# Expert selection per token tile, slots found by one-hot products, and half of the modulation moved to the end of the scan stage

## The chip, the core and the metric

The kernel runs on one core of a Trainium2 chip, as one launch. The metric is the device time of that core in microseconds, from the first to the last instruction with what lies around them; smaller is better.

## The reference

One encoder layer on 2048 tokens of width 1024: a modulated norm, a mixer (a gated linear recurrence on one half, a chunked gated linear attention on the other), a projection, a second modulated norm and a mixture of experts. Cut to what the change touches:

```python
mod = silu(c) @ ada_w + ada_b                     # 1024 -> 6 * 1024
sh_mix, sc_mix, g_mix, sh_ffn, sc_ffn, g_ffn = split(mod, 6)
h = rms_norm(x, norm_mix_w) * (1 + sc_mix) + sh_mix
x = x + g_mix * hybrid_mixer(h, ...)
h = rms_norm(x, norm_ffn_w) * (1 + sc_ffn) + sh_ffn
g_logits = h @ wg_r + bg_r                        # 4 groups; the best one is taken
e_logits = h @ we_r + be_r                        # 32 experts; best 2 of the group's 8
w_tok = softmax(g_logits)[best] * softmax(top_v)
# the 4096 (token, expert) pairs are sorted by expert into rows padded to 128 per expert:
dest = pstart[e] + rank within the expert
tok_buf[dest] = token                             # row -> token
y_buf = (silu(xb @ w_gate[e]) * (xb @ w_up[e])) @ w_down[e]     # per block of 128 rows
x = x + g_ffn * (y_buf rows of each token, times w_tok)
out = rms_norm(x, final_norm_w)
```

## The kernel before

Every stage is a block of its own: each engine has its own list of instructions, order between engines comes from semaphores, and a barrier of all engines stands between two stages. Nothing is scheduled; the order on an engine is the order in the code. The stages:

- **Modulation** (`phase_modulate`). `ada_w` (25 MB) comes in 12 chunks of 512 columns through three buffers; SyncE's queue loads them (L140), each as soon as TensorE has used the chunk three before (L292, or L296 and L298 for the gates). Chunks 0 to 3 are shift and scale of the mixer, 4 and 5 its gate, 6 to 9 shift and scale of the feed-forward half, 10 and 11 its gate. Then x is handled in four blocks of 512 tokens: ScalarE squares it and takes the root, VectorE makes 1/root (L245) and scales x (L251), TensorE transposes, ScalarE and VectorE apply shift and scale (L197, L258), ScalarE rounds to fp32r (L202, L207), GpSimd takes the remainder (L168) and stores each of the 32 slices of 512 KB to HBM (`hh`, L171), with four buffers between. GpSimd also loads x, the third and fourth block behind the first slice of the first and second block, on the same queue. After block i, TensorE computes chunks 4+2i and 5+2i (`modulation(n)`) and VectorE copies them out (`chunk_out(n)`, L226, L228).
- **Inputs and scans** (`mix_lru_inputs`, `mix_scans`). In the last part of `mix_scans` (s = TAIL) the recurrence is over: TensorE makes 12 units of the projection (`stream_unit`, L970, 24 matmuls each; units 0 to 3 with `w_fb`, 4 to 7 with `w_v`, 8 to 11 again with `w_fb`), whose weights SyncE's queue loads into the two buffers (L669 for `w_v`). VectorE does three last state updates.
- **Chunks** (`mix_chunks`): linear attention in 16 chunks.
- **Output** (`phase_output`): 16 tiles of 128 tokens through the projection and the norm. TensorE makes the 36 routing logits of a tile (L1802), VectorE only copies them out (L1756).
- **Route** (`phase_route`). VectorE works on all 16 tiles at once in a long chain of small dependent instructions (the best group, the best two experts by max and max_index, weights, one-hot rows `oh`, running sums `pre`, L1905 to L1944), TensorE counts (L1984 to L1987), and VectorE makes from the counts the first row of each expert, each pair's row `dest` and the table of windows (L1950 to L1978).
- **Experts** (`phase_experts`). GpSimd scatters the token numbers into a list in HBM (`slot_tok`) with 32 indirect DMAs of 128 numbers each (L2114), waits for all, reads 128 of them back (L2093) and gathers those rows of x (L2099) for the first window of 128 rows. TensorE transposes them (L2256), VectorE and ScalarE apply shift and scale, and up to 63 windows follow (48 in this execution), each with 48 matmuls for gate and up (L2285) and 24 for down (L2270). Weights are split into two fp32r parts by ScalarE (L2139), VectorE (L2200, gate and up) and GpSimd (L2107, down), for a new expert only; their raw pieces come in one buffer per piece, on SyncE's queue.
- **Combine** (`phase_combine`): the two expert rows of each token are gathered and added.

The pattern that decides where the gather may start is

```python
for i in range(TOK_TILES):
    for k in range(2):
        pool.indirect_dma_start(t["slot_tok"], ..., g["token"][:, i:i + 1], None).then_inc(scattered, 16)
pool.wait_ge(scattered, 16 * 2 * TOK_TILES)
fetch(0, 0)
gather(0, 0, 0)
```

## Time and profile before

| | us |
|---|---|
| median of 3 runs | 2749.37 (2747.3 to 2754.95) |
| the profiled execution, whole time | 2742.26 |
| its span, first to last instruction | 2740.1 |
| TensorE busy in it | 2275.9 (83%) |
| VectorE, ScalarE, GpSimd busy | 1494.5, 1157.4, 1124.8 |
| mean granted TensorE clock | 0.904 of 2.4 GHz |

The profile is one execution. A row of its timeline gives start, duration, engine, line, operation, output and inputs with their shapes, how many instructions are merged in it, and in brackets the idle time of that engine before it and what ended that. PE is TensorE (PEld its weight loads), DVE VectorE, ACT ScalarE, POOL GpSimd, and an engine with a q (SPq, POOLq) its queue of DMA issues and register work. A matmul of plain fp32 shows as two records, one of fp32r as one.

### The profile page before, as it was taken

What the parts mean: (1) busy time and instruction counts of PE and PEld (TensorE: products, weight loads), DVE (VectorE), ACT (ScalarE), POOL (GpSimd) and SP (SyncE); (2) the same over time, 40 slices, a digit from 0 to 9 for tenths busy, and PEclk for the clock granted to TensorE, in tenths of its full rate; (3) what the DMA queues carried; (4) which work ended last, traced back from release to release, by engine and by line L of the source; (5) the groups of instructions that cost most, each with busy time, mean ns of one, the idle gap of its engine ahead of it and who ended that gap; (6) DMA issues with size and microseconds to landing.
All of it is one profiled execution on the core that took longest, in us unless ns stands there. A gap on an engine that the chain in (4) does not pass through costs nothing. (4 is left out here: it accounts for less than half of the span.)

```text
span 2740.1 us, 38664 instructions
## 1 busy us (share of the span) xinstructions
PE 2275.9 (83%) x11447; PEld 1784.9 (65%) x11448; DVE 1494.5 (55%) x1827; ACT 1157.4 (42%) x1602; POOL 1124.8 (41%) x976
## 2 busy tenths in 40 slices
PE   6789968988969999985799922999999999999920
PEld 2258846666858787875688812777877877777720
DVE  1221125766158777787222251856657676677739
ACT  1422226666134444443111112654556465566524
POOL 1531221111056666666222224543454345454545
PEclk9889989999989999987899956999999999999965
DMA  8956833433667878643334324677667687788648
GB/s 297 355 213 232 288 140 140 156 135 125 241 214 248 289 252 298 211 163 139 118 133 140 110 70 123 248 281 277 227 255 253 248 319 279 272 291 289 254 156 350
DMA packets 320474, 604.71 MB, mean 221 GB/s; under 512 B 21983, under 2 KB 144983, under 8 KB 314858
## 3 DMA queue, kind: packets, MB, share of 16 engines
q1 hardware_dynamic: 278458, 449.07, 47.4%
q0 software_dynamic: 32688, 120.68, 11.8%
q10 hardware_dynamic: 9216, 33.56, 3.0%
q8 instruction: 59, 0.97, 0.1%
q14 instruction: 53, 0.43, 0.0%
HBM read 456.38 MB, written 146.85 MB: 220 GB/s over the span
## 5 line engine op out<-in xcount | busy, mean ns | idle before, releaser
L2139 ACT ACTIVATE e_w_hi<-e_raw 128x2048 fp32r<-128x2048 f32 x192 | 358.3, 1909 | 158.9 <-issue 62.0
L2200 DVE TENSOR_TENSOR e_w_lo<-e_raw,e_w_hi 128x2048 fp32r<-128x2048 f32 x128 | 363.6, 2878 | 105.1 <-ACT e_w_hi L2139 104.8
L2107 POOL TENSOR_TENSOR e_w_lo<-e_raw,e_w_hi 128x2048 fp32r<-128x2048 f32 x64 | 328.2, 5149 | 136.2 <-ACT e_w_hi L2139 129.8
L1613 PE MATMUL fill_ps<-h_slice,fill_w 128*128 128x512 f32 x864 | 229.1, 413 | 0.0
L1185 POOL TENSOR_TENSOR keys<-keys,blocks 128x256 f32<-128x256 f32 x160 | 140.2, 896 | 146.7 <-PE h_bank L1550 127.8
L1613 PEld LDWEIGHTS fill_ps<-h_slice,fill_w 128*128 128x128 f32 x864 | 161.6, 195 | 42.3 <-issue 1.5
L2285 PE MATMUL e_gate_ps<-e_w_hi,e_x_hi 128*128 128x512 f32 x384 | 162.3, 423 | 16.6 <-issue 12.9
L1550 PE MATMUL h_bank<-queries,keys 64*128 64x128 f32 x1536 | 119.4, 298 | 45.8 <-DVE score L1442 23.7
L2285 PE MATMUL e_gate_ps<-e_w_lo,e_x_hi 128*128 128x512 f32 x384 | 154.4, 402 | 0.0
L2285 PE MATMUL e_up_ps<-e_w_lo,e_x_hi 128*128 128x512 f32 x384 | 154.3, 402 | 0.0
L2285 PE MATMUL e_up_ps<-e_w_hi,e_x_hi 128*128 128x512 f32 x384 | 154.2, 402 | 0.0
L2285 PE MATMUL e_gate_ps<-e_w_hi,e_x_lo 128*128 128x512 f32 x384 | 154.0, 401 | 0.0
L2285 PE MATMUL e_up_ps<-e_w_hi,e_x_lo 128*128 128x512 f32 x384 | 153.9, 401 | 0.0
L1442 DVE COPY_PREDICATED score<-masks,h_bank 128x512 f32<-128x512 int32 x224 | 151.7, 731 | 0.5
L2093 POOL DMA_DIRECT2D e_idx<-slot_tok x50 | 28.4, 567 | 301.0 <-DMA e_xrow<-xh,e_idx 296.9
L1550 PEld LDWEIGHTS h_bank<-queries,keys 64*128 64x128 f32 x1536 | 100.8, 199 | 66.9 <-issue 62.3
L2270 PE MATMUL e_y_ps<-e_w_hi,e_p_hi 128*128 128x512 f32 x384 | 121.7, 398 | 16.6 <-POOL e_w_lo L2107 16.6
L1185 DVE TENSOR_TENSOR queries<-queries,blocks 128x256 f32<-128x256 f32 x160 | 105.8, 701 | 47.2 <-PE h_bank L1550 45.8
L2270 PE MATMUL e_y_ps<-e_w_hi,e_p_lo 128*128 128x512 f32 x384 | 121.6, 398 | 0.0
L2270 PE MATMUL e_y_ps<-e_w_lo,e_p_hi 128*128 128x512 f32 x384 | 121.4, 397 | 0.0
L958 PE MATMUL s_bank<-h_slice,w_fb 128*128 128x512 f32 x384 | 96.2, 408 | 25.9 <-SPq L68 25.7
L2099 POOL DMA_INDIRECT e_xrow<-xh,e_idx x49 | 84.1, 1717 | 81.2 <-DMA e_idx<-slot_tok 72.0
(350 smaller groups left out, 4975.0 us busy)
## 6 DMA issues: line engine op xcount, KB each, us to landing
e_raw<-in_expert_w_gate SPq DMA_DIRECT2D x128, 512.0 KB, 6.3
e_raw<-in_expert_w_up SPq DMA_DIRECT2D x128, 512.0 KB, 7.9
e_raw<-in_expert_w_down SPq DMA_DIRECT2D x64, 1024.0 KB, 6.7
h_slice<-hh SPq DMA_DIRECT2D x80, 512.0 KB, 5.1
fill_w<-w SPq DMA_DIRECT2D x36, 1024.0 KB, 6.9
ada<-in_ada_w SPq DMA_DIRECT2D x12, 2048.0 KB, 13.8
ybuf<-e_y ACTq DMA_DIRECT2D x48, 512.0 KB, 6.9
hh<-h_st POOLq DMA_DIRECT2D x32, 512.0 KB, 6.8
```

The lines of the kernel that those rows point to most:

```text
L958: mm = pe.matmul(proj_ps[m][:], wfb[:, k, a, m * P:(m + 1) * P], hs[:, k, b, :], start=(k == 0 and a == 0 and b == 0), stop=(k == KD - 1 a ...
L1185: last = eng.tensor_tensor(target(at_level(tiles, l + 1), l, bit, 0), source(at_level(tiles, l), l, bit, 0), factors(r, l, bit, queries), ...
L1442: ins = dve.copy_predicated(score[r][:, two * CT:(two + 1) * CT, :], masks[:, l, :].unsqueeze(1).to_broadcast([P, CT, P]), bank[2 * ((l + ...
L1550: mm = pe.matmul(bank[2 * ((l + 1) % 2) + half][:, j * P:(j + 1) * P], at_level(keys_at, l)[at, 0, j, :], at_level(queries_at, l)[at, 0, j ...
L1613: mm = pe.matmul(fill_ps[u % 2][:], f_w[u % 3][:, k, a, :], hs[:, k, b, :], start=(k == 0 and term == 0), stop=(k == KD - 1 and term == 2))
L2093: pool.dma_start(idx[r][:], t["slot_tok"][ds(v * P, P), :]).then_inc(idx_in[r], 16)
L2099: pool.indirect_dma_start(xrow[r][:], None, t["xh"], bass.IndirectOffsetOnAxis(ap=idx[r][:], axis=0)).then_inc(x_in[r], 16)
L2107: pool.tensor_tensor(w_lo[p][:], raw[p][:], w_hi[p][:].bitcast(F32), ALU.subtract).then_inc(lo_done[p], 1)
L2139: nc.scalar.activation(w_hi[p][:], raw[p][:], ACT.Copy).then_inc(hi_done[p], 1)
L2200: dve.tensor_tensor(w_lo[p][:], raw[p][:], w_hi[p][:].bitcast(F32), ALU.subtract).then_inc(lo_done[p], 1)
L2270: mm = pe.matmul(y_ps[:, h * BANK:(h + 1) * BANK], a[:, kk, :], b[p][:, k, h * BANK:(h + 1) * BANK], start=(kk == 0 and a is p_hi and b is ...
L2285: mm = pe.matmul(out[:], a[r][:, kk, :], b[p][:, k, h * BANK:(h + 1) * BANK], start=(kk == 0 and a is x_hi and b is w_hi), stop=(kk == KD ...
```

## The change

Three edits.

1. **Modulation.** Chunks 6 to 11 of `ada_w` leave the first stage. The gate bias of the feed-forward half goes into `gates[:, 1, :]` there by two small matmuls. The six chunks are done in the last part of `mix_scans`: GpSimd's queue loads each as two halves of 1 MB into the free buffers of the recurrence, VectorE sums the 8 rows per partition with the condition as scalar (`ada_parts`), TensorE sums over partitions and replicates with one matmul of ones (`replicate`), VectorE takes the diagonal or adds to the gate (`ada_finish`).
2. **Selection by tile.** In the output stage VectorE follows each tile's logits with the whole selection for that tile, in 12 dependent steps, up to the one-hot rows and the running sum. The route stage begins with the counting matmuls. The weights are computed after the table of windows.
3. **Slots by one-hot products.** Each pair's row is split into low 7 bits (`low`) and the rest (`high`). In the experts stage VectorE makes one-hot matrices of both (128 and 64 wide), GpSimd multiplies the high one by the token number, and 32 fp32 matmuls give, in one PSUM bank, the token of each row; VectorE copies it to `slots`. The list in HBM, its clearing, the scatter and the reads back are gone; `fetch` is a copy of a column. SyncE's queue waits for `slots_done` before it loads the down weights of window 0, since their raw buffers hold the low one-hot matrices.

```diff
-            rounds(sp, ADA_CHUNKS // 3, ada_chunks)
+            rounds(sp, ADA_EARLY // 3, ada_chunks)
...
+            def late_ada(n):
+                for half in range(2):
+                    b = n % 2 * 2 + half
+                    if n >= 2:
+                        pool.wait_ge(ada_used[b], n // 2)
+                    pool.dma_start(ada_half[b], ...).then_inc(ada_in[b], 16)
...
+                for j in range(KD):
...
+                    if j == 0:
+                        ins = dve.tensor_scalar(part(n), w, g["cond"][:, 0:1], None, ALU.mult)
+                    else:
+                        ins = dve.scalar_tensor_tensor(out=part(n), in0=w, scalar=g["cond"][:, j:j + 1], in1=part(n),
+                                                       op0=ALU.mult, op1=ALU.add)
...
+            def replicate(n):
+                pe.wait_ge(ada_sum, n + 1)
+                if n >= 2:
+                    pe.wait_ge(ada_out, n - 1)
+                pe.matmul(gate_ps[n % 2][:], g["ones"][:], part(n), start=True, stop=True).then_inc(ada_rep, 1)
...
                         stream_unit(u)
+                        if u >= 5:
+                            replicate(u - 5)
...
+                        if k in (1, 3, 5):
+                            replicate(3 + k // 2)
...
             def logits(n):
                 dve.wait_ge(rt_mm, n + 1)
+                dve.tensor_copy(g8[:, 0:N_GROUPS], rt_ps[:, 0:N_GROUPS])
+                dve.tensor_copy(g["logits"][:, at, :], rt_ps[:, 0:ROUTES].unsqueeze(1)).then_inc(lg, 1)
+                c.link(dve.max(gm8[:], g8[:]))
+                c.link(dve.max_index(gi8[:], gm8[:], g8[:]))
...
+                c.link(dve.tensor_tensor(line(g["pre"][:, ds(n + 1, 1), :]), line(g["pre"][:, at, :]), line(g["both"][:, at, :]), ALU.add))
...
             def body(w, r, i):
+                if not at_least(w, 1):
+                    q.wait_ge(slots_done, 1)
                 load(w, range(GU, PIECES))
...
-                pool.dma_start(idx[r][:], t["slot_tok"][ds(v * P, P), :]).then_inc(idx_in[r], 16)
+                pool.tensor_copy(idx[r][:], slots[:, ds(v, 1)]).then_inc(idx_in[r], 1)
...
+            for k in range(2):
+                dve.tensor_tensor(high_hot[k], iota128[:, 0:HEAD]..., bcast_inner(g["high"][:, k, :], HEAD), ALU.is_equal).then_inc(high_set, 1)
+            for k in range(2):
+                dve.tensor_tensor(low_hot[k], iota128[:]..., bcast_inner(g["low"][:, k, :], P), ALU.is_equal).then_inc(low_set, 1)
+            dve.wait_ge(slot_mm, 1)
+            dve.tensor_copy(slots[:, 0:HEAD], y_ps[:, 0:HEAD]).then_inc(slots_done, 1)
             split(0, range(GU))
...
+            for k in range(2):
+                pe.wait_ge(low_set, k + 1)
+                pe.wait_ge(high_tok, k + 1)
+                for i in range(TOK_TILES):
+                    mm = pe.matmul(y_ps[:, 0:HEAD], low_hot[k][:, i, :], high_hot[k][:, i, :], ...)
+            mm.then_inc(slot_mm, 1)
```

TensorE in the modulation stage, from the first transposes of x (`xn`) to the end of the stage, before:

```order
L323 MATMUL m_bank<-ident,xn 128x128 x32
L292 MATMUL m_bank<-ada,cond 1x512 x16
L323 MATMUL m_bank<-ident,xn 128x128 x32
L308 MATMUL m_bank<-ones,lines 128x1 x16
L296 MATMUL m_bank<-ada,cond_rep 128x512 x8
L298 MATMUL m_bank<-lines,ones 128x512
L296 MATMUL m_bank<-ada,cond_rep 128x512 x8
L298 MATMUL m_bank<-lines,ones 128x512
```

These are the last two blocks of x and the chunks around them. The same engine, from the first block to the end of the stage, in the changed kernel:

```order
7 L325 MATMUL m_bank<-ident,xn 128x128 x32
8 L298 MATMUL m_bank<-ada,cond_rep 128x512 x8
9 L300 MATMUL m_bank<-lines,ones 128x512
10 L298 MATMUL m_bank<-ada,cond_rep 128x512 x8
11 L300 MATMUL m_bank<-lines,ones 128x512
12 L325 MATMUL m_bank<-ident,xn 128x128 x96
```

Behind the first block only chunks 4 and 5 are left; the transposes of the other three blocks follow with nothing between.

TensorE at the end of `mix_scans`, units 4 to 11, before (`ident` turns keys, `a_ktok` is a state product):

```order
91 L970 MATMUL s_bank<-h_slice,w_v 128x512 x24
92 L1010 MATMUL s_bank<-ident,a_k 128x128 x4
93 L970 MATMUL s_bank<-h_slice,w_v 128x512 x24
94 L1019 MATMUL s_bank<-v_tile,a_ktok 128x128 x4
95 L970 MATMUL s_bank<-h_slice,w_v 128x512 x48
96 L970 MATMUL s_bank<-h_slice,w_fb 128x512 x96
```

The same place in the changed kernel (`ones` is the replicating matmul):

```order
85 L1055 MATMUL s_bank<-h_slice,w_v 128x512 x24
86 L1113 MATMUL s_bank<-lru_o,ones 128x512
87 L1104 MATMUL s_bank<-v_tile,a_ktok 128x128 x4
88 L1055 MATMUL s_bank<-h_slice,w_v 128x512 x24
89 L1113 MATMUL s_bank<-lru_o,ones 128x512
90 L1055 MATMUL s_bank<-h_slice,w_v 128x512 x24
91 L1113 MATMUL s_bank<-lru_o,ones 128x512
92 L1055 MATMUL s_bank<-h_slice,w_fb 128x512 x24
93 L1113 MATMUL s_bank<-lru_o,ones 128x512
94 L1055 MATMUL s_bank<-h_slice,w_fb 128x512 x24
95 L1113 MATMUL s_bank<-lru_o,ones 128x512
```

Six matmuls stand between the units, each behind a wait for VectorE's sum, and the units behind them wait with them.

GpSimd from the end of the route stage to the first gathers, before:

```order
510 L1891 DMA slot_tok<-zero_i 128x66
511 L1845 UNCONDITIONAL_BRANCH
512 L67 ISA
513 L2089 UNCONDITIONAL_BRANCH
514 L2114 DMA slot_tok<-token,dest 8448x1 x32
515 L2093 DMA e_idx<-slot_tok 128x1
516 L2099 DMA e_xrow<-xh,e_idx 128x1024
```

And in the changed kernel (`e_xt` and `e_y` hold the high one-hot matrices):

```order
523 L2202 MEMSET e_slots 128x2
524 L2203 IOTA iota 128x128
525 L2204 IOTA token 128x16
526 L2208 TENSOR_TENSOR e_xt<-e_xt,token 128x1024
527 L2208 TENSOR_TENSOR e_y<-e_y,token 128x1024
528 L2183 COPY e_idx<-e_slots 128x1
529 L2189 DMA e_xrow<-xh,e_idx 128x1024
```

The 32 scatters are gone, and two products of 128x1024 and a copy stand before the first gather.

## Rows read from the trace of the kernel before

**Rows 1.** Busy time by stretches: length, each engine (instructions), granted clock, DMA share, GB/s:

```profile
1589.00:1692.00 103.00, 6.02 (x14) 3.42 (x14) 40.72 (x163) 11.53 (x12) 42.04 (x46) 0.50 0.40 108
1692.00:2642.00 950.00, 892.82 (x4032) 717.80 (x4032) 616.15 (x557) 532.85 (x573) 437.53 (x159) 0.98 0.70 254
```

**Rows 2.** Timeline, the end of the modulation stage, GpSimd and VectorE:

```profile
157.65 0.55 POOL L171 DMA_DIRECT2D hh<-h_st  x1 [0.30 <-POOL h_st L168]
...
167.76 0.69 DVE L228 COPY gates<-m_bank 128x512 f32<-128x512 f32 x1 [7.42 <-PE m_bank L298]
```

**Rows 3.** Timeline, blocks of x in the modulation stage, ScalarE, GpSimd, VectorE:

```profile
74.66 0.63 ACT L207 ACTIVATE h_st<-h_raw 128x512 fp32r<-128x512 f32 x1 [8.19 <-DMA hh<-h_st]
...
117.52 1.26 POOL L168 TENSOR_TENSOR h_st<-h_raw,h_st 128x512 fp32r<-128x512 f32 x1 [7.59 <-ACT h_st L202]
...
128.92 0.63 ACT L207 ACTIVATE h_st<-h_raw 128x512 fp32r<-128x512 f32 x1 [1.93 <-DMA hh<-h_st]
...
135.31 0.15 DVE L245 RECIPROCAL rstd<-std 128x4 f32<-128x4 f32 x1
```

**Rows 4.** Tile w_v at the end of the scan stage: its use and its load:

```profile
L970 PE MATMUL s_bank<-h_slice,w_v x96: 392/394/483, 710.9 to 734.4; 128*128 128x512 f32 x96
L669 SPq DMA_DIRECT2D w_v<-w x1: 1267/1267/1267, 688.0 to 688.0; - x1
...
DMA to landing us min/median/max: 16.4/16.4/16.4
```

**Rows 5.** Busy time by stretches, while w_v lands (DMA share 1.06, GB/s last):

```profile
690.00:700.00 10.00, 10.00 (x51) 8.28 (x50) 3.72 (x11) 1.68 (x3) 2.30 (x3) 1.00 1.06 382
```

**Rows 6.** Timeline: 8 plain fp32 matmuls; 512 elements on VectorE; the last four units:

```profile
159.53 7.13 PE L296 MATMUL m_bank<-ada,cond_rep 128*128 128x512 f32 x16
...
691.81 0.68 DVE L904 TENSOR_TENSOR a_decayed<-s_ring,a_p 128x512 f32<-128x512 f32 x1
...
734.68 22.56 PE L970 MATMUL s_bank<-h_slice,w_fb 128*128 128x512 f32 x96
```

**Rows 7.** Timeline of VectorE in the output stage, one tile:

```profile
1453.53 0.19 DVE L1756 COPY logits<-rt_ps 128x36 f32 x1
...
1458.67 1.28 DVE L1765 SCALAR_TENSOR_TENSOR x<-lru_ps,stat,x_row 128x1024 f32<-128x1024 f32 x1 [4.89 <-PE lru_ps L1811]
1464.85 1.22 DVE L1769 TENSOR_TENSOR x<-x,hg_ps 128x1024 f32<-128x1024 f32 x1 [4.89 <-PE hg_ps L1811]
```

**Rows 8.** Timeline of VectorE in the route stage:

```profile
1588.71 0.19 DVE L1756 COPY logits<-rt_ps 128x36 f32<-128x36 f32 x1 [7.27 <-PE rt_ps L1803]
...
1606.18 3.58 DVE L1944 TENSOR_TENSOR pre<-pre,both 128x32 f32<-128x32 f32 x16
...
1613.91 0.69 DVE L1950 TENSOR_TENSOR over<-cnt_ps,iotaJ 128x512 f32<-128x512 f32 x1 [4.14 <-PE cnt_ps L1987]
...
1626.70 0.28 DVE L1978 CAST window<-table 1x264 int32<-1x264 f32 x1
```

**Rows 9.** Timeline of GpSimd and TensorE from the first scatter to the first expert matmuls:

```profile
1628.45 1.06 POOL L2114 DMA_INDIRECT slot_tok<-token,dest  x1 [35.95 <-POOLq L68]
...
1682.20 0.99 POOL L2099 DMA_INDIRECT e_xrow<-xh,e_idx  x1 [2.58 <-DMA e_idx<-slot_tok]
...
1686.69 1.57 PEld L2256 LDWEIGHTS e_xt_ps<-ident,e_xrow 128*128 128x128 f32 x8 [72.95 <-DMA e_xrow<-xh,e_idx]
...
1692.34 0.77 PE L2285 MATMUL e_gate_ps<-e_w_hi,e_x_hi 128*128 128x512 f32 x1 [3.68 <-DVE e_x_lo L2217]
...
1696.68 0.40 PE L2285 MATMUL e_gate_ps<-e_w_hi,e_x_lo 128*128 128x512 f32 x1
```

**Rows 10.** Timeline, prices: small fp32 matmuls at either clock, and a split on VectorE:

```profile
1262.52 2.00 PE L1581 MATMUL h_bank<-b_v,score 128*128 128x64 f32 x16
...
1584.47 3.63 PE L1802 MATMUL rt_ps<-wrs,xh_t 128*128 128x36 f32 x16 [1.11 <-ACT xh_t L1732]
...
1639.30 2.29 DVE L2200 TENSOR_TENSOR e_w_lo<-e_raw,e_w_hi 128x2048 fp32r<-128x2048 f32 x1 [0.47 <-ACT e_w_hi L2139]
```

More of the change, by code:

```diff
@@ L34 @@
 ADA_CHUNKS = 6 * D // BANK
+ADA_EARLY = ADA_CHUNKS // 2
 SURE = ASSIGN // P
+PICKS = 12
 W_EXPERT, W_NEW, W_COUNT, W_BEFORE = range(4)
@@ L279, in _ @@
                           start=True, stop=True).then_inc(fin_ps, 1)
+            for q in range(2):
+                pe.wait_ge(cols_sb, q + 2)
+                pe.matmul(bank[5 + q][:], g["ones"][HEAD:HEAD + 1, :], bias_row[:, D + q * BANK:D + (q + 1) * BANK],
+                          start=True, stop=True).then_inc(fin_ps, 1)
             pe.wait_ge(rep_done, 1)
@@ L342, in persistent2 @@
     g["logits"] = sb("logits", [P, TOK_TILES, ROUTES])
[L343 to L345 removed]
+    g["window"] = sb("window", [1, 4, WINDOWS + 3], I32)
+    part = lambda n: g["cols"][:, n * 2 * TOK_TILES:(n + 1) * 2 * TOK_TILES].rearrange("p (k t) -> p k t", k=2)
+    g["low"], g["high"] = part(0), part(1)
+    g["weight"] = [part(2)[:, k, :] for k in range(2)]
+    g["dest"] = [part(3)[:, k, :].bitcast(U32) for k in range(2)]
 def persistent3(nc, ctx, g):
     sb = lambda n, s, d=F32: ctx.enter_context(nc.sbuf_tensor(n, s, d))
[L350 removed]
+    T_ = TOK_TILES
+    g["gm"], g["em"] = sb("gm", [P, T_, 1]), sb("em", [P, T_, 2])
+    g["iota32"] = sb("iota32", [P, EXPERTS])
+    g["oh"] = [sb(f"oh{k}", [P, T_, EXPERTS]) for k in range(2)]
+    g["both"] = sb("both", [P, T_, EXPERTS])
+    g["pre"] = sb("pre", [P, T_ + 1, EXPERTS])
 def pos(value):
@@ L1941, in _ @@
-            c.link(last)
-            c.link(dve.tensor_tensor(both[:], oh[0][:], oh[1][:], ALU.add))
-            for i in range(T_):
-                ins = dve.tensor_tensor(pre[:, i + 1, :], pre[:, i, :], both[:, i, :], ALU.add)
-                if i < T_ - 1:
-                    c.link(ins)
-                else:
-                    ins.then_inc(both_done, 1)
+            dve.tensor_tensor(ge_[:], lg[:, :, 0:N_GROUPS], bcast_inner(g["gm"][:, :, 0], N_GROUPS), ALU.subtract).then_inc(gexp, 1)
@@ L2297, in body @@
                 tr.then_inc(at_mm, 1)
+            for k in range(2):
+                pe.wait_ge(low_set, k + 1)
+                pe.wait_ge(high_tok, k + 1)
+                for i in range(TOK_TILES):
+                    mm = pe.matmul(y_ps[:, 0:HEAD], low_hot[k][:, i, :], high_hot[k][:, i, :],
+                                   start=(k == 0 and i == 0), stop=(k == 1 and i == TOK_TILES - 1))
+            mm.then_inc(slot_mm, 1)
             turn(0, 0, 0)
```

253 lines of the change are left out of this document (155 added, 98 removed).

## The prediction

> **What bounds the kernel now.** I read the busy time by stretches first, then the timeline of the places that the edits touch. The expert stage is TensorE's: 892.8 of 950 us busy at a clock of 0.98 [rows 1]. Between the last logits and the first expert matmul, 103 us pass in which TensorE works 6 and the clock falls to 0.50 [rows 1]. This gap is a chain: VectorE's small steps up to the running sum at 1609.8, the count on TensorE, the table until 1627.0 [rows 8], then scatters, waits and the read back, from 1628.45 until the gather's issue at 1682.20, its landing at 1686.69 and the first expert matmul at 1692.34 [rows 9]. The modulation stage ends with VectorE's copy of the last chunk at 168.45, while GpSimd issued its last store at 157.65 [rows 2]. The end of the scan stage is TensorE's: the last four units run without a gap until 757.24 [rows 6]. In the output stage VectorE waits twice per tile, 4.89 us each [rows 7].
>
> **Modulation stage.** Six chunks leave. The first four come before x as now, and chunks 4 and 5 stand behind block 0 as now, so block 0 starts when it does now. What then sets the end is the chain of x: ScalarE, GpSimd's subtraction and store, ScalarE's squares of the next block, VectorE's reciprocal. The third block is nearly undisturbed: from GpSimd's first subtraction at 117.52 to the next reciprocal at 135.31, 17.8 us, of which about 1.3 was VectorE behind a chunk's copy; with 5.7 from a reciprocal to GpSimd's next start, a block takes about 22.3 [rows 3]. In the first block ScalarE waits 8.19 us for a store to land [rows 3]: that store stands behind a load of x on one queue, so most of this wait stays; one like it is in the second block. I reckon 1.6 us less in block 0, 3.8 in block 1, 1.3 in block 2: the last store issues at 151.0 instead of 157.65 and lands some 4 us later, so the stage ends near 155 instead of 168.45: **-13.5 us**. If no block gets shorter it is -7; if all run at 22.3, -17.
>
> The bias matmuls added at the start take two more pairs of matmul and copy, about 3.4 us, before the first chunk of `ada_w` has landed: nothing.
>
> **End of the scans.** Eight plain fp32 matmuls take 7.13 us [rows 6], so the six replications cost 6 x 0.89 = 5.3 us on TensorE, which bounds there. VectorE sums a chunk in 8 steps of about 0.72 (0.68 for 512 elements [rows 6] and a link), folds it in 1.5, 7.1 in all, beside the 6.5 us that TensorE needs for 24 matmuls and one replication. It starts the third chunk some 5 us ahead of TensorE's need, and loses 0.6 per chunk, so the cover holds; if it is gone, a few us are late. The 12.6 MB of loads are new traffic. `w_v`, 4.2 MB, is issued at 688.0 and lands 16.4 us after its issue, with first use at 710.9 [rows 4], so it has about 5 us to spare, and the engines are full while it lands (share 1.06, 382 GB/s [rows 5]). GpSimd issues 4 MB of the new loads at the same time. If both move side by side, some 8.5 MB pass before `w_v` is there, 24 us at the pace of its landing: 1.6 late; if `w_v` went first, nothing; if last, 5 late. I take 2. The Trainium skill ("DMA: Bandwidth & Descriptors", Queues, rings and completion order) says that each DMA engine goes round between queues packet by packet, which is the side by side case; an order by issue would give 0. Together **+7.5 us**, bounds +5 and +15 (both weight loads late by 5).
>
> **Selection by tile.** 17 instructions for a tile in 12 dependent steps. The nearest rows are the same operations in the route stage and the running sum, 16 dependent steps in 3.58 us, 0.22 each [rows 8]. Steps of a pair (max_index, one-hot) cost 0.3, so a tile takes about 3 us, and 4 to 5 with address arithmetic in the loop. VectorE waits 4.89 us right behind the logits and 4.89 again before its next work [rows 7], and nobody waits for it in between but for the accumulator, which TensorE needs a whole product later: 9.8 us of cover, cost 0. For the last tile nothing covers it: +3.0, counted below.
>
> **Gap, in steps.** Last logits done at 1588.90 [rows 8]; selection of the last tile 3.0; barrier 1.4 (now 1.47 from the table's end to the first scatter [rows 8, 9]); count matmul 1.1; `over` to `start` 2.1; wait for the 512-wide counting matmuls, now behind the small one, 1.3; `pos` and both `dest` 4.0; `low` and `high` 1.1; table 6.8; weights 1.2; barrier 1.5. These sum to 23.5, where now it is 39.6 until the first scatter. Of them the table and `dest` are as now [rows 8]. Then: index row 0.4; two one-hots of 1024 (1.2 each) and one of 2048 (2.29 [rows 10]) until the products may start, 4.8; 32 products of 64 columns; copy 0.4; four splits of gate and up on VectorE, now behind the copy and so on the path, 4 x 2.35 = 9.4; shift, scale and split of x, 3.6. The gather runs beside the splits: 0.5 + 4.5 [rows 9] + 2.0 for the transposes, under 9.4.
>
> The products: at the higher level (2.4 GHz) 8 such matmuls took 2.00 us, so 32 take 8.0; at the lower 8 of 36 columns took 3.63, so 14.5 [rows 10]. TensorE has idled before and starts at the lower of its two levels, 1.2 GHz, as in the gap now [rows 1]; the first expert matmul takes 0.77, one 4.3 us later 0.40 [rows 9]. I take 4 us slow and the rest fast, 9.7.
>
> 23.5 + 0.4 + 4.8 + 9.7 + 0.4 + 9.4 + 3.6 = 51.8, against 1692.34 - 1588.90 = 103.4 now: **-51.6 us**, bounds -45 (products slow, tails of a few steps longer) and -56.
>
> **Expert stage.** GpSimd's read back per window becomes a copy; GpSimd is not what TensorE waits for there, so 0. The down weights of window 0 are now issued only with `slots_done`, 12 us ahead of the first expert matmul, and needed as parts some 25 us after it: landing 8, ScalarE 3.8 and GpSimd 10 leave about 15 us.
>
> **Sum.** -13.5 + 7.5 - 51.6 = -57.6. The profiled execution took 2742.26 us, its span 2740.1: 2684.7. That execution lies 7.1 under the median of the runs shown; a median should lie as far over again, 2691.8. I forecast **2691 us**.
>
> **Rivals.**
> - *Little from the modulation stage, much lost at the scans' end.* If the stores of the x chain are as slow as now, the first gives 7; if both weight loads are late, the second costs 15: -7 + 15 - 51.6 = -43.6, about 2706. For it: the 8.19 us wait is on the chain's own queue. Against: the fourth block's pace. 0.13.
> - *The expert stage gives part back.* Now its weights have 60 us to arrive; then 12. If loads of the first new experts came over 15 us late, TensorE would wait for them: up to 10 us, 2701. Against: 254 GB/s on average in the stage [rows 1] where 382 are shown [rows 5]. 0.08.
> - *Slower: VectorE paces the output stage.* The cover is 9.8 us per tile; above it each us costs 16. At 17 instructions the point is 0.58 us each. At 1 us each, as dynamic addresses might make them, 16 x (17 - 9.8) = 115 us are lost: 2691 + 115 = 2806. It outweighs the gain of 57.6 from 0.8 us each. Rows show 0.15 to 0.2 for such instructions, and 0.19 for the one copy with a dynamic address [rows 7]. 0.03.
> - *The scatter's time only moves.* If something else, a barrier or the first weights, held the expert stage, the gap would shrink by the selection alone, about 15 us: 2691 + 36 = 2727. Against: the first splits ran at 1639.30, 53 us ahead of TensorE [rows 10]. 0.04.
> - *As forecast*, 2680 to 2700: 0.72.
>
> About 0.3%, 8 us, is what a measurement of this kernel can tell from no change; all rivals but one lie beyond it on the faster side. **Faster 0.96, same 0.01, slower 0.03.** The range takes in the first two rivals and the bounds of the products and of the modulation stage: 2677 to 2707.
>
> **What would show it.** In the changed profile: the modulation stage's end near 155 with a store last; w_v's first matmul at 711 to 716 and the last unit's end near 765 (less what the first stage gave); no wait of TensorE in the output stage; from the last logits to the first expert matmul about 52 us, with the products in 8 to 15; the expert stage as long as now, 946 us from its first matmul. A long idle time in front of the replications, or before the first down products, would make the forecast wrong, and so would tiles of more than 15 to 16.5 us in the output stage.

## The result: 40 us faster, 18 us short of the forecast

| | before | after |
|---|---|---|
| median of 3 runs, us | 2749.37 | 2709.09 (2708.93 to 2712.31) |
| profiled execution, us | 2742.26 | 2712.31 (span 2710.5) |
| TensorE, VectorE busy, us | 2275.9, 1494.5 | 2255.8, 1564.5 |

The ratio is 0.986, 95% interval 0.9837 to 0.9883. The forecast was 2691 with a range of 2677 to 2707: the sign was right, the time lies 2 us outside the range.

To see where the rest went I cut the span at first instructions that both kernels have: the first matmul of `mix_lru_inputs`; of the last part of `mix_scans` (the tail); of `mix_chunks`; of the output stage; the copy of the last logits; the first expert matmul; the first instruction of the combine stage. Each kernel was profiled twice more later (e13 to e16 below), so the table gives the mean of three profiles and their values.

| stretch, us | before | after | difference | forecast |
|---|---|---|---|---|
| modulation stage | 179.7 (180.1, 177.8, 181.3) | 172.4 (171.8, 173.9, 171.4) | -7.4 | -13.5 |
| inputs and scans | 505.9 | 504.8 | -1.1 | 0 |
| tail of the scans | 89.3 (89.5, 89.3, 89.3) | 102.6 (102.5, 102.8, 102.5) | +13.2 | +7.5 |
| chunks | 555.5 (553.1, 553.6, 559.9) | 561.3 (563.4, 557.0, 563.6) | +5.8 | 0 |
| output to last logits | 261.4 (260.3, 263.4, 260.4) | 263.8 (262.8, 265.6, 262.9) | +2.4 | 0 |
| gap to first expert matmul | 107.9 (103.6, 107.7, 112.5) | 62.1 (62.1, 62.0, 62.1) | -45.9 | -51.6 |
| experts | 955.0 (950.9, 958.0, 956.1) | 947.2 (945.9, 946.3, 949.4) | -7.8 | 0 |
| combine, end | 96.3 | 98.5 | +2.2 | 0 |

The differences sum to -38.6, close to the -40.3 of the medians. The profiled execution that the forecast rests on was the quickest of the three of the kernel before: in the gap it waited least for the scattered list to land (GpSimd 4.1 us before its read back; 8.9 and 13.7 in the other two, which is most of the spread of the gap before).

**The modulation stage after**, timeline of ScalarE (its waits for `hh` stores in the first two blocks) and GpSimd (last store, first load of the next stage); compare [rows 2, 3]:

```profile
75.85 0.63 ACT L209 ACTIVATE h_st<-h_raw 128x512 fp32r<-128x512 f32 x1 [8.69 <-DMA hh<-h_st]
...
102.66 0.63 ACT L209 ACTIVATE h_st<-h_raw 128x512 fp32r<-128x512 f32 x1 [8.14 <-DMA hh<-h_st]
...
155.07 0.57 POOL L173 DMA_DIRECT2D hh<-h_st  x1 [0.30 <-POOL h_st L170]
162.65 1.45 POOL L463 DMA_DIRECT2D w_raw<-in_w_in  x2 [7.01 <-POOLq L70]
```

Both 8 us waits are still there; the last store goes out 2.6 us earlier than in [rows 2], not 6.7, and 7.6 us pass from it to the next stage's first load, where I had counted 4 and a barrier of 1.4.

**The tail after**, timeline of ScalarE and TensorE, and the time from issue to landing of the stores of `lru_r` to `tiles` (700 to 730 us):

```profile
713.31 1.02 PE L1113 MATMUL s_bank<-lru_o,ones 128*128 128x512 f32 x2
...
718.18 0.60 ACT L838 ACTIVATE lru_r<-s_bank 128x512 f32<-128x512 f32 x1 [16.60 <-DMA tiles<-lru_r]
718.68 0.59 ACT L797 ACTIVATE a_ktok<-s_bank 128x512 f32<-128x512 f32 x1
719.37 2.04 PE L1104 MATMUL s_bank<-v_tile,a_ktok 128*128 128x128 f32 x8 [5.04 <-issue]
...
721.07 7.49 PE L1055 MATMUL s_bank<-h_slice,w_v 128*128 128x512 f32 x24
...
DMA to landing us min/median/max: 12.1/14.0/15.6
```

The kernel before at the same place: ScalarE's copy and TensorE's 8 matmuls, which wait for no store, and the landing of the same stores (700 to 740 us):

```profile
716.75 0.60 ACT L805 ACTIVATE lru_r<-s_bank 128x512 f32<-128x512 f32 x1 [5.90 <-PE s_bank L970]
...
722.58 1.05 PE L1019 MATMUL s_bank<-v_tile,a_ktok 128*128 128x128 f32 x8
...
DMA to landing us min/median/max: 2.3/4.1/6.1
```

ScalarE may not reuse a quarter of `R` until its store has landed. It waited 16.6 us for one, its next copy (`a_ktok`) was late, and TensorE stood for 5.04 us and ran the next 8 matmuls and a unit at the lower clock (2.04 us where the ones before took 1.05, 7.49 where a unit takes 5.85). 5.0 + 1.0 + 1.6 makes 7.7 unrounded, and in these two profiles 13.0 - 7.7 = 5.3 is left for the six replications. Two things make the store late: it is issued 29.5 us behind the start of the tail instead of 26.7, since a state update on VectorE, for which SyncE's queue waits, now stands behind the first chunk's sum; and it takes 12 us and more to land. `w_v` took 19.8 us to land instead of 16.4 and was not late: its first matmul stands 25.1 us behind the first of the tail, as before.

**One tile of the output stage after**, VectorE from the copy of the logits to its two waits, against [rows 7]:

```profile
1468.28 0.15 DVE L1864 COPY pick_g<-rt_ps 128x4 f32<-128x4 f32 x1
...
1472.55 0.19 DVE L1887 TENSOR_TENSOR pre<-pre,both  x1 [0.16 <-DVE both L1886]
1472.86 0.16 DVE L1892 RECIPROCAL stat<-stat 128x1 f32<-128x1 f32 x1
1473.46 1.28 DVE L1897 SCALAR_TENSOR_TENSOR x<-lru_ps,stat,x_row 128x1024 f32<-128x1024 f32 x1 [0.43 <-PE lru_ps L1943]
1479.65 1.22 DVE L1901 TENSOR_TENSOR x<-x,hg_ps 128x1024 f32<-128x1024 f32 x1 [4.91 <-PE hg_ps L1943]
```

The selection takes 4.5 us and eats the first wait (4.89 before, 0.43 now); the second stands. TensorE waits for none of it.

**The gap after**, timeline; `e_xt`, `e_y` and `e_raw` hold the one-hot matrices (L2324 high, L2327 low), L2208 is GpSimd's product with the token number, L2405 the slot products, L2330 the copy to `slots`:

```profile
1605.23 0.18 DVE L1865 COPY logits<-rt_ps 128x36 f32<-128x36 f32 x1
...
1628.90 0.24 POOL L2203 IOTA iota<- 128x128 f32 x1
...
1630.55 2.74 POOL L2208 TENSOR_TENSOR e_xt<-e_xt,token 128x1024 f32<-128x1024 f32 x1 [1.32 <-DVE e_xt L2324]
...
1631.45 7.90 DVE L2327 TENSOR_TENSOR e_raw<-iota,cols 128x2048 f32<-128x2048 f32 x2
...
1633.26 3.94 POOL L2208 TENSOR_TENSOR e_y<-e_y,token 128x1024 f32<-128x1024 f32 x1
...
1635.49 7.09 PE L2405 MATMUL e_y_ps<-e_xt,e_raw 128*128 128x64 f32 x32 [21.04 <-DVE e_raw L2327]
...
1642.38 7.03 PE L2405 MATMUL e_y_ps<-e_y,e_raw 128*128 128x64 f32 x32
...
1649.59 8.89 DVE L2293 TENSOR_TENSOR e_w_lo<-e_raw,e_w_hi 128x2048 fp32r<-128x2048 f32 x4
1649.74 2.18 POOL L2183 COPY e_idx<-e_slots 128x1 int32<-128x1 int32 x1 [12.54 <-DVE e_slots L2330]
...
1652.86 2.18 POOL L2189 DMA_INDIRECT e_xrow<-xh,e_idx  x1 [0.94 <-POOL e_idx L2183]
...
1661.64 1.97 PE L2358 MATMUL e_xt_ps<-ident,e_xrow 128*128 128x128 f32 x8 [12.23 <-DMA e_xrow<-xh,e_idx]
...
1667.29 0.77 PE L2387 MATMUL e_gate_ps<-e_w_hi,e_x_hi 128*128 128x512 f32 x1 [3.68 <-DVE e_x_lo L2310]
```

Up to GpSimd's first work at 1628.9 the steps sum to the forecast (23.5 us). Then three are longer: the low one-hots take 3.98 us each, not 2.29, beside GpSimd's multiplications; the products take 13.9, not 9.7; and the gather's rows come 12 us behind the slots, not 5. The first of these looks like turns: GpSimd's two products end at 1633.29 and 1637.20, VectorE's two one-hots at 1635.4 and 1639.4, so that about 2.2 and 1.8 us pass from one engine's end to the other's. No run here takes GpSimd's products away, so this is read from one stretch and not tested.

### The profile page after: what moved, and what is told of

Its sections match the earlier page's. It is cut to its first block and busy times, and to the rows that moved or that the text cites. A ratio compares the mean times of both kernels' runs of the same rounds, so it can differ in the third digit from the quotient of the medians.

```text
span 2710.5 us, 39035 instructions
## 1 busy us (share of the span) xinstructions
PE 2255.8 (83%) x11395; PEld 1793.2 (66%) x11396; DVE 1564.5 (58%) x2057; ACT 1157.8 (43%) x1602; POOL 1119.9 (41%) x958
## 3 DMA queue, kind: packets, MB, share of 16 engines
q0 software_dynamic: 33296, 133.18, 13.2%
## 5 line engine op out<-in xcount | busy, mean ns | idle before, releaser
L2197 POOL TENSOR_TENSOR e_w_lo<-e_raw,e_w_hi 128x2048 fp32r<-128x2048 f32 x64 | 321.4, 5043 | 187.9 <-ACT e_w_hi L2232 175.8
L2183 POOL COPY e_idx<-e_slots 128x1 int32 (+1 forms) x50 | 34.5, 690 | 298.0 <-DMA e_xrow<-xh,e_idx 285.5
L571 PE MATMUL p_bank<-h_slice,w_x 128*128 128x512 f32 x384 | 91.8, 400 | 29.9 <-DVE w_x L524 29.9
```

The costliest lines, as they stand in the source:

```text
L571: mm = pe.matmul(bank[(first + m) % 8][:], w[v][:, k, a, m * P:(m + 1) * P], hs[:, k, b, :], start=(k == 0 and a == 0 and b == 0), stop=(k ...
L2183: pool.tensor_copy(idx[r][:], slots[:, ds(v, 1)]).then_inc(idx_in[r], 1)
L2197: pool.tensor_tensor(w_lo[p][:], raw[p][:], w_hi[p][:].bitcast(F32), ALU.subtract).then_inc(lo_done[p], 1)
```

## The experiments

"Before" is a run of the kernel before on the same chip, and ratios are to it. Between executions the chunk stage alone differs by some 7 us, so single terms are read from the stretches.

### Edit 1: what it gains and loses (e1, e5, e6, e7, e9)

**e1**: `phase_modulate` and `mix_scans` of the kernel before, the rest as changed.

```diff
-            rounds(sp, ADA_EARLY // 3, ada_chunks)
+            rounds(sp, ADA_CHUNKS // 3, ada_chunks)
```

> The changed kernel with edit 1 undone: all twelve chunks of ada_w in the first stage, nothing late in the scans. Theory A (from the two traces): edit 1 gained 7 to 8 us in the first stage and lost 12.9 at the end of the scans, so undoing it starts the chunk stage 3.7 us earlier, at 765.6 instead of 769.3; the 10 us by which the chunk stage was longer in the one profiled execution are chance and have nothing to do with the edit: total 2705. Theory B: the longer chunk stage belongs to edit 1 as well: total 2695. The prediction's own terms (-13.5 and +7.5) would give 2715.

Measured: 2701.55 us, ratio 0.9815 (0.9789 to 0.984). Tail 89.7; the chunk stage starts at 776.3, where the changed kernel's three profiles have 779.0, 781.1 and 779.1. Edit 1 costs 3 to 5 us instead of giving 6 (one profile of e1 against three).

**e5**: the loads of x for the third and fourth block on another queue.

```diff
+            for i in (2, 3):
+                sp.wait_ge(xn_done, i - 1)
+                sp.wait_ge(sq_done, i - 1)
+                sp.dma_start(xg[i % 2][:], ...).then_inc(x_late[i % 2], 16)
...
-                    if k == 0 and i < 2:
-                        load(i + 2)
```

> The changed kernel with the loads of the third and fourth block of x on SyncE's queue, behind its last chunk of ada_w, instead of behind the first hh store on GpSimd's queue. In the changed kernel ScalarE waits 8.69 and 8.14 us for hh stores in the first two blocks, and the next stage's first weight load is issued at 162.65. Theory A: these stores wait in GpSimd's queue behind the 2 MB of x; moved away, both blocks take the 22 us of the undisturbed ones, the next stage starts near 153, and the total is 2699. Theory B: it is the amount in flight, not the queue: the stores stay about as slow, the start moves by 2 us at most, total 2707.

Timeline of e5, ScalarE's longest wait for a store in the second block (in the first it is 3.05), and the next stage's first load:

```profile
93.64 0.63 ACT L208 ACTIVATE h_st<-h_raw 128x512 fp32r<-128x512 f32 x1 [2.90 <-DMA hh<-h_st]
...
155.97 1.45 POOL L467 DMA_DIRECT2D w_raw<-in_w_in  x2 [6.86 <-POOLq L70]
```

The 8 us waits are gone, and the stage ends 6.7 us earlier (155.97 against 162.65): theory A, at two thirds of its size. The total does not show it clear of noise (2711.59, ratio 0.9823, 0.9791 to 0.9856, which overlaps the 0.9837 to 0.9883 of the changed kernel): chunk stage 564.3 and experts 949.3 in its profile.

**e6**: e1 plus the late loads, which nobody reads. **e7**: the changed kernel with `update(work[1][0])` ahead of `ada_parts(0)`.

> The kernel of e1 (modulation early) with only the twelve late loads of ada_w added in the scans, issued by GpSimd where the changed kernel has them; nothing reads them, VectorE and TensorE do no late work. From the first tail unit to the first matmul of the chunk stage e1 takes 89.7 us, the changed kernel 102.5. Theory A: what was lost beyond the six replications is ScalarE waiting for its store of the tiles, slowed by the loads: the wait appears here too, the stretch is 5 to 8 us longer than in e1, 95 to 98. Theory B: it comes from the order on VectorE (the state update behind the sums of the first chunk): the stretch is as in e1, 89.7.

> The changed kernel with the sums of the first late chunk behind VectorE's second state update instead of ahead of it. Theory A (loads slow the stores): the stretch from the first tail unit to the chunk stage stays at 102.5, within 1 us. Theory B (order on VectorE): the update and the stores of the tiles behind it on SyncE's queue are 3 us earlier, ScalarE's wait goes from 16.6 us to under 10, and the stretch is 95 to 97.

e6, timeline of ScalarE and TensorE in the tail, and the landing of the `tiles` stores:

```profile
724.23 0.60 ACT L834 ACTIVATE lru_r<-s_bank 128x512 f32<-128x512 f32 x1 [15.60 <-DMA tiles<-lru_r]
...
725.41 2.05 PE L1048 MATMUL s_bank<-v_tile,a_ktok 128*128 128x128 f32 x8 [4.88 <-issue]
...
749.80 25.31 PE L999 MATMUL s_bank<-h_slice,w_fb 128*128 128x512 f32 x96 [10.68 <-DMA w_fb<-w]
...
DMA to landing us min/median/max: 6.1/20.2/26.6
```

Loads alone bring the wait back, 15.60 and 4.88 us, with no late work on VectorE or TensorE and the store issued 26.7 us behind the start of the tail. Since nothing paces them here, they are also denser than in the changed kernel: they hold up `w_fb` for 10.68 us, and the tail takes 109.6. The total is 2726.61.

In e7 the tail is 102.0 (102.5 to 102.8 in the changed kernel), the total 2708.75, as theory A has it. But its trace shows something that the length of the stretch hides. e7, timeline of ScalarE and TensorE:

```profile
711.38 0.60 ACT L838 ACTIVATE lru_r<-s_bank 128x512 f32<-128x512 f32 x1 [8.77 <-DMA tiles<-lru_r]
...
715.19 1.05 PE L1104 MATMUL s_bank<-v_tile,a_ktok 128*128 128x128 f32 x8
...
731.20 1.12 PE L1113 MATMUL s_bank<-lru_o,ones 128*128 128x512 f32 x2 [2.91 <-DVE lru_o L959]
```

ScalarE waits 8.77 us instead of 16.60, under the 10 of theory B, and TensorE no longer stops for it. Instead it stops three times in front of a replication whose sum is late, 4.8 us in all, and runs one unit at the lower clock (7.40 us). So the loads are enough to bring the store wait (e6), but with them there VectorE's order decides which of the two waits TensorE meets (e7), at nearly the same price.

**e9**: can the tail be had for the replications alone? The order on VectorE is that of e7.

```diff
+                    for m in range(CT):
+                        pool.wait_ge(u_out[m], 16)
                     for n in range(2, LATE):
                         late_ada(n)
```

> The changed kernel with GpSimd holding the late loads of the third and later chunks until the four stores of tiles of the first units have landed, and with the order of e7. Theory A (from e6: the loads slow the stores for which ScalarE waits): the stores land in some 4 us instead of 12 to 16, TensorE no longer stops for 5 us, and the stretch from the first tail unit to the chunk stage is 89.7 + 5.3 for the replications = 95 us, 96 with a little left, instead of 102.5; total 2703. Rival: VectorE's sums become late instead, since their chunks land 10 us later: replications wait, 100 or more.

e9, timeline of TensorE, then the DMA traffic of the tail (676 to 760 us):

```profile
734.47 2.07 PE L1115 MATMUL s_bank<-lru_o,ones 128*128 128x512 f32 x2 [4.97 <-DVE lru_o L961]
735.55 8.48 PE L1057 MATMUL s_bank<-h_slice,w_fb 128*128 128x512 f32 x24
```

```profile
DMA packets 9940, 29.42 MB, mean 350 GB/s; under 512 B 592, under 2 KB 4688, under 8 KB 9552
```

The rival. There is no stop for the stores, as there was none in e7 already (ScalarE waits 9.01 us here, 8.77 there), and holding the loads adds to the other one: 4.97 us stand in front of a replication whose chunk is late. The tail took 104.5 us, the total 2712.87 (ratio 0.983, 0.9799 to 0.986). 29 MB at 350 GB/s are near the 382 GB/s of [rows 5], where the kernel before moved 237 GB/s in its tail: in three arrangements of this traffic (changed kernel, e7, e9) TensorE stopped for a transfer, each time another or at another place.

### Edit 2: the selection (e2)

**e2**: the changed kernel with only the logits copied in the output stage, and the batched selection of 16 tiles at the start of `phase_route`.

```diff
-                c.link(dve.max(gm8[:], g8[:]))
...
+            for i in range(T_):
+                last = dve.max(gm[:, i, :], g8[:, i, :])
+            c.link(last)
```

> The changed kernel with edit 2 undone: the selection of all 16 tiles at the start of the route stage, weights still behind the table, slots by products. Theory A: the selection is worth what moved off the path: 20.9 us from the last logits to the end of the running sum before, 4.7 now with the barrier, so the gap from the last logits to the first expert matmul is 78 us instead of 61.9, and nothing changes in the output stage: total 2725. Rival: VectorE's small instructions cost TensorE 0.13 us per tile in the output stage (15.56 against 15.43 us between two logits), so that stage is 2 us shorter here and the total is 2723. Second rival: the selection by tile hides nothing more than the 3 us of a tile's steps, total 2712.

Measured: gap 74.9 instead of 62.1, total 2720.33, ratio 0.9899 (0.9873 to 0.9925). The selection is worth 12.8 us, 3 less than theory A has, and the output stage is no shorter without it (29.2 to the first and 233.4 to the last logits, 29.4 and 233.4 with it). So the 2.4 us in that stage are not its price.

### Edit 3: the gap (e3, e4, e8, e10)

**e3**:

```diff
+            for _ in range(6):
+                pe.matmul(gate_ps[:], g["ones"][:], g["gates"][:, 0, 0:BANK], start=True, stop=True)
             for k in range(2):
                 pe.wait_ge(low_set, k + 1)
```

> The changed kernel with six plain fp32 matmuls of 512 columns on TensorE ahead of the slot products, in time in which it waits for the one-hot matrices; their result is overwritten. Theory A: the 14.0 us of the products are the lower clock alone (granted 0.50 all through); with the clock raised ahead they take 8.0, and the gap is 56 us instead of 61.9: total 2703. Rival: the clock is not raised by matmuls as small as the products, or falls again in them; they stay near 14 and the total near 2709.

Busy time by stretches, first of the changed kernel in its products, then of e3 (the number behind the five engines is the granted clock):

```profile
1635.50:1642.40 6.90, 6.90 (x33) 6.90 (x33) 3.85 (x1) 4.64 (x3) 1.70 (x1) 0.50 1.04 386
1642.40:1649.40 7.00, 7.00 (x33) 6.82 (x32) 0.00 (x0) 2.65 (x2) 0.00 (x0) 0.50 0.04 13
```

```profile
1627.00:1631.00 4.00, 4.00 (x19) 2.38 (x18) 4.00 (x2) 1.91 (x1) 4.00 (x2) 1.00 1.04 364
1631.00:1635.00 4.00, 4.00 (x38) 4.00 (x37) 2.22 (x1) 2.07 (x2) 0.07 (x1) 1.00 1.04 397
```

For 13.9 us TensorE is busy without a break and its clock stays at the lower level, 1.2 GHz. Raised beforehand by six large matmuls it holds the upper one, 2.4 GHz, through the products: 7.3 us instead of 13.9, gap 55.9, total 2707.87 (ratio 0.9849, 0.9827 to 0.9871).

**e4**: `split(0, range(GU))` ahead of `dve.wait_ge(slot_mm, 1)`.

> The changed kernel with VectorE's four splits of the first gate and up weights ahead of its wait for the products, not behind the copy of the slots. Theory A: GpSimd's copy and its gather issue took 2.18 us each because VectorE split beside them; without it they take 0.2 and 1.0 and the landing follows 3.5 us after the issue as before, so the gather's rows are there at 6 us instead of 12 behind the slots, the gap is 56 instead of 61.9: total 2703. Rival B: the landing waits behind the weight loads on the DMA engines (share 1.03 there), which only come sooner now; the gather lands 9 us behind the slots, gap 59, total 2706.

Timeline of e4, GpSimd's copy and gather, and the transposes that wait for the rows:

```profile
1654.82 0.18 POOL L2183 COPY e_idx<-e_slots 128x1 int32<-128x1 int32 x1 [12.54 <-DVE e_slots L2331]
...
1655.95 1.10 POOL L2189 DMA_INDIRECT e_xrow<-xh,e_idx  x1 [0.94 <-POOL e_idx L2183]
...
1664.64 1.97 PE L2358 MATMUL e_xt_ps<-ident,e_xrow 128*128 128x128 f32 x8 [10.14 <-DMA e_xrow<-xh,e_idx]
```

Both theories hold a part. Without VectorE's splits beside it GpSimd's copy takes 0.18 us instead of 2.18 and the issue 1.10 instead of 2.18 (A), but the rows land 7.6 us after the issue, beside the weights' loads (B). Gap 60.0, total 2711.45 (ratio 0.9856, 0.9829 to 0.9883), not to be told from the changed kernel.

**e8**: e3 and e4 together, and the down weights of the first window behind the gather.

```diff
-                    q.wait_ge(slots_done, 1)
+                    q.wait_ge(x_in[0], 16)
```

> The changed kernel with the six warming matmuls of e3, the splits ahead of the slots of e4, and the down weights of the first window issued only when the first gather has landed. Theory A: the gather landed 7.6 us after its issue in e4 since 2 MB of down weights were ahead or beside it; alone it takes 3.5, so slots at 31.6 us after the last logits (37 with slow products), rows at 38, first expert matmul at 44: total 2694. Theory B: loads for the next windows of gate and up, which the early splits release, keep the engines full, and the gather still takes 7.6: gap 48, total 2698. A loss would be down weights that come late for the first window: TensorE would wait up to 10 us there.

The rows now land 3.6 us after the issue, as theory A has it. But the products were done at 1640.0, and the copy of the slots stood behind four splits until 1644.85, so the gap is 54.6 where I had said 44; total 2701.49, ratio 0.9808 (0.9776 to 0.9841). I had put the splits under products of 14 us and forgotten that the same kernel makes these 7.

**e10**: as e8, with VectorE in another order.

```diff
+            split(0, range(EARLY))
             dve.wait_ge(slot_mm, 1)
             dve.tensor_copy(slots[:, 0:HEAD], y_ps[:, 0:HEAD]).then_inc(slots_done, 1)
-            split(0, range(GU))
+            dve.wait_ge(asked, 1)
+            split(0, range(EARLY, GU))
```

> The changed kernel with warming matmuls as in e3, the down weights behind the first gather as in e8, and VectorE in the order: two splits, copy of the slots, then the other two splits once GpSimd has issued the gather. In e8 the slots stood 4.9 us behind the four splits. Theory: slots 4 us earlier than in e8, GpSimd's copy and issue undisturbed, rows 4.7 us after the issue, last two splits under that wait: gap 50 us instead of 54.6 (e8) and 62.1 (changed kernel). Rival: the splits that come later hold TensorE at the third piece, which is needed 12 to 15 us after the first expert matmul: none of it is lost in that case either; if it is, the expert stage is longer than 948.

Timeline of e10:

```profile
1641.21 0.21 DVE L2334 CAST e_slots<-e_y_ps 128x64 int32<-128x64 f32 x1
...
1642.58 4.56 DVE L2296 TENSOR_TENSOR e_w_lo<-e_raw,e_w_hi 128x2048 fp32r<-128x2048 f32 x2 [1.16 <-POOLq L2193]
1642.61 1.10 POOL L2190 DMA_INDIRECT e_xrow<-xh,e_idx  x1 [0.94 <-POOL e_idx L2184]
1647.33 1.97 PE L2363 MATMUL e_xt_ps<-ident,e_xrow 128*128 128x128 f32 x8 [6.61 <-DMA e_xrow<-xh,e_idx]
```

Gap 50.3, as expected, and the expert stage is not longer (940.6). One run, 2691.21. Here the gather's issue begins with a split of VectorE, 0.03 us behind it, and still takes 1.10 us: a split beside it is not enough to make it 2.18, and what else it takes is open.

### All together (e11, e12)

> e5, e9 and e10 together: x on SyncE's queue, stores first in the tail, gap in the new order. If the terms add: -7 in the first stage, -7 in the tail, -12 in the gap against the changed kernel at 0.985 of the kernel before: 2709 - 26 = 2683, ratio to before 0.975. If the chunk stage takes its longer form more often in this arrangement, 5 more.

> The same with edit 1 undone: all chunks of ada_w in the first stage (x of the later blocks on SyncE's queue between them), gap as in e10. First stage bound by the last chunk's matmuls and at best 3 us shorter than in the kernel before, tail 89.7. Against e11 it loses about 7 + 5 in the first stage and wins 5.3 in the tail: 2690, ratio 0.978.

e11: 2691.26 us, ratio 0.9759 (0.9731 to 0.9787). e12: 2687.27, ratio 0.9736 (0.971 to 0.9762). The first stage is 164.1 and 176.9 us, the tail 103.3 and 89.6, the gap 50.2 and 50.3. With every other repair made, chunks late or early is worth about the same; e12, which needs none of the code for late chunks, beats the kernel before by 2.6% and the changed one by about 1.3%, by the ratios.

### Stretches that nobody touched (e13 to e18)

**e13 to e16**: both kernels again.

> The kernel before, unchanged, profiled again. The chunk stage took 553.1 us in its profiled execution and 556.0 to 564.3 in eleven profiles of kernels with the change or parts of it, the output stage 260.3 against 262.6 to 265.7; neither stage's work on TensorE is changed. Theory A (chance of an execution): a second profile of the kernel before shows 556 to 564 and 262 or more as well. Theory B (the change makes these stages longer): 553 and 260 again.

> As e13, a third profile of the kernel before. Theory A: chunk stage anywhere from 553 to 564, output stage 260 to 266. Theory B: 553 and 260 again.

> The changed kernel, profiled again. Theory A: chunk stage anywhere from 553 to 564 (563.4 in its first profile), so that before and changed kernel have the same spread. Theory B: 556 or more, never 553. In both the first stage ends near 172, the tail of the scans takes 102.5 and the gap 62, within 1 us, since these do not hang on the clock's chance.

> As e15, a third profile of the changed kernel. Stretches: first stage 172, tail 102.5, gap 62, each within 1 us; chunk stage 553 to 564 by theory A, 556 to 564 by theory B.

The times are 2752.72, 2763.66, 2711.48 and 2719.99; the stretches stand in the table above. There is chance (the chunk stage jumps by 6 to 7 us, the output stage by 3), but also a shift: 553.1, 553.6 and 559.9 against 557.0, 563.4 and 563.6, 260.3 and 263.4 against 262.8 and 265.6. Each theory held a part.

**e17**: the kernel before with its tiles moved in SBUF, no instruction changed.

```diff
+        pad1=sb("pad1", [P, KD]),
...
+    g["pad2"] = sb("pad2", [P, 184])
...
+            own.enter_context(nc.sbuf_tensor("pad3", [P, 2160], F32))
             phase_output(nc, t, g)
```

> The kernel before with three unused tiles in SBUF (32, 736 and 8640 bytes per partition), so that the tiles of the chunk stage and of the output stage lie where they lie in the changed kernel; no instruction differs. Three profiles of the kernel before show a chunk stage of 553.1, 553.6 and 559.9 us and an output stage of 260.3, 263.4 and 260.4; all of the changed kernel's kind 556.0 to 564.3 and 262.6 to 265.7. Theory A: the addresses make the difference of 0.15 us per tile: output stage 262.6 or more here, and the matmuls of the projection at a median of 393 to 394 ns. Theory B: addresses do nothing: output stage 260.3 (or 263.4 if it falls in the upper of the two levels) with the median of 389.

The matmuls of the output stage's second half, answers by tile (min/median/max ns): before (second profile), e17, and the changed kernel.

```profile
L1811 PE MATMUL hg_ps<-fill_w,merged_hi x256: 389/389/478, 1334.4 to 1577.4; 128*128 128x512 f32 x128
```

```profile
L1813 PE MATMUL hg_ps<-fill_w,merged_hi x256: 387/393/481, 1343.4 to 1588.8; 128*128 128x512 f32 x128
```

```profile
L1943 PE MATMUL hg_ps<-fill_w,merged_hi x256: 387/393/480, 1349.6 to 1593.5; 128*128 128x512 f32 x128
```

Theory A. The output stage takes 265.5 us (30.5 and 235.0), the chunk stage 556.7, and the median goes from 389 to 393 ns, to the changed kernel's value. The times of the stages are one profile against three with a spread of 3 and 7 us; the median is 389 in all three profiles of the kernel before.

**e18**: e12 with the chunk stage's tiles at their old places.

```diff
-    g["window"] = sb("window", [1, 4, WINDOWS + 3], I32)
+    g["window"] = g["logits"][0:1, :, :]...bitcast(I32)...
+    g["pad"] = sb("pad", [P, 80])
```

> The kernel of e12 with the tiles of the chunk stage at the places that they have in the kernel before: cond is a tile of the first stage again, the table of windows lies in the logits' tile (read out by then), and a pad of 320 bytes makes up for the tiles gone; the tiles that the output stage makes for itself still lie 8640 bytes higher. Theory A (e17: places cost 0.8% of a matmul's time): chunk stage 553.5 or 560 as in the three profiles of the kernel before, 3 us less than 556.9 in e12 or 563.4 in the changed kernel; output stage 260.3 or 263.4 if h_slice and fill_w are what matters, 262.6 or 265.6 if it is the stage's own tiles. Total 2682 to 2685, ratio to before 0.972. Theory B: nothing changes, 2687, 0.974.

Chunk stage 553.0 (556.9 in e12), output stage 262.7: the former got its time back (one profile), the latter did not (its matmuls stay at 394 ns), so there it is the stage's own tiles. The total, 2687.81 (ratio 0.9767, 0.9744 to 0.979), cannot be told from e12.

## Why the prediction was right and wrong

The sign, the place of the gain and the sum of the steps up to the one-hots were right. Three terms failed, all three too hopeful: the modulation stage by 6.1 us, the tail by 5.7 and the gap by 5.7 against the mean of three profiles. The stretches that I had put at nothing moved by -1.1, +5.8, +2.4, -7.8 and +2.2, together 1.5: that they nearly cancel is luck.

- **Modulation stage, -13.5; it was -7.4.** The step that failed is the one block by block: 1.6, 3.8 and 1.3 us less. From one reciprocal to the next the blocks took 0.3 more, 2.4 less and 1.6 less. The first two kept their 8 us store wait, and e5 shows why: the store stands behind 2 MB of x on one queue. I had named that and still taken 3.8 us off the second. The landing of the last store plus the barrier took 7.6 us, not the 4 that I added and a barrier of 1.4. My lower bound, -7, was the value.
- **Tail, +7.5; it was +13.2.** The replications cost about what I said (5.3 as the rest of a sum; in the undisturbed units behind, 6.45 us for a unit and a replication against 5.64 for a unit give 0.81 each, 4.9 for six). The 2 us for `w_v` were wrong (0), and already by the rows: 8.5 MB at the 382 GB/s of [rows 5] take 22.3 us, and the first use is 22.9 behind the issue; it has 6.5 us to spare and not 5. The missing 7.7 came from a user of the bandwidth that I had not listed: the stores of `tiles`, for which ScalarE waits before it may write again. e6 shows that the loads alone bring this wait; e7 and e9 show that without it the sums are late instead, which my "the cover holds" had ruled out: TensorE waits 4.8 and 6.0 us for them. The page "DMA: Bandwidth & Descriptors" of the Trainium skill (Queues, rings and completion order) says that an engine goes round between the queues packet by packet. The stores fit that: they take 14 us to land instead of 4 while another queue carries the loads, though `w_v`, the load ahead of them on SyncE's queue, had landed. I had applied it to the weights alone.
- **Selection by tile, 0, and +3.0 for the last tile.** Right in kind: 4.5 us per tile, TensorE waits for none of it, 3.5 us at the end. But of the 9.8 us of cover only the first half lies where the selection stands, and 0.43 us of that are left.
- **Gap, -51.6; -41.5 against the profile used, -45.9 against three.** The first 23.5 us came out within 0.1. Then: one-hots until the products may start 6.6 us, not 5.2 (beside GpSimd's products); products 13.9, not 9.7 ("4 us slow and the rest fast"; e3 shows that the clock never rose, the slow bound of 14.5 was near); the gather, 12 us and 2.0 of transposes where I had 5.0 + 2.0 under 9.4 us of splits (e4, e8: VectorE's splits ahead of the copy and the issue cost 3 us, the weights' traffic another 3 to 4; with both out of the way, in e10, rows come 5.9 us behind the slots). 1.4 + 4.2 + 4.5 = 10.1.
- **Expert stage, 0; it was 5 to 8 shorter.** The rival of late weights did not come. Why it is shorter no run here separates: TensorE's waits for VectorE's product fall from 23.5, 26.1 and 24.2 us to 20.3, 18.6 and 21.8, which is about half of it.
- **Chunk and output stage, 0; +5.8 and +2.4.** Of these, about 3 and 2.4 us are the moved tiles as far as e17 and e18 tell, the rest looks like chance.
- **The offset of 7 us.** Using the medians' distance from the profile was right in kind: the profiled execution was a quick one (2742.26), and three average 2753.

Of the rivals, the first came nearest (2706): little from the modulation stage and much lost in the tail. I gave it 0.13. That its total is near is in part luck: it loses 15 us in the tail for late weights, which were not late, and leaves the gap at -51.6, which was the least certain term of all.

## What to carry to other kernels

Work moved to a stage "with spare time" has to be asked for its traffic, not only for its engine: list every transfer of that stage that somebody waits for, the stores that free a buffer too, and sum the bytes against the stretch. And when an experiment leaves a length unchanged, look whether the same wait is still there: in e7 it was another. Where a chain is rebuilt, ask of each new step which clock TensorE has there and what the other engines do beside it; here 12 of the 62 us in the gap went with six throwaway matmuls, one exchanged wait and another order of splits. Also profile the kernel before more than once when stages are compared to a few us.

## What was not expected of the hardware

- TensorE ran 64 matmul records of 64 columns, busy without a break for 13.9 us, at a granted clock of 0.50; after six plain fp32 matmuls of 512 columns the same ones ran at 1.00 in 7.3 us (e3).
- A one-element-per-partition copy on GpSimd took 2.18 us beside VectorE's splits and 0.18 without; it ended at 1651.92, with VectorE's first split (1649.59 + 2.28). VectorE's low one-hots took 3.98 us beside GpSimd's multiplications, where a split of that size takes 2.29 [rows 10]. Whether the one-hots would take 2.29 alone no run shows.
- With no instruction changed, other places of the tiles in SBUF made matmuls of the output stage 1% longer (389 to 393 ns) and the chunk stage 3 us longer (e17); put back, the chunk stage was at 553.0 again (e18). Which property of an address does it is open.
